# A decoder layer on eight cores: the transposes and the output projection of the mixer in two halves

**Profile.** How to read it: one execution, slowest core, us unless ns; L and a number is a source line. 1 busy time by engine, 2 the same in 40 slices (tenths; PEclk the granted TensorE clock), 3 DMA queues, 4 the chain that set the end, 5 groups by cost and what they waited for, 6 DMA issues and landing times.

```text
span 1311.7 us, 16312 instructions; the slowest of 8 cores (1298.6 to 1311.7 us)
## 1 busy us (share of the span) xinstructions
PE 996.4 (76%) x5588; PEld 502.9 (38%) x5588; DVE 433.1 (33%) x702; ACT 372.1 (28%) x712; POOL 218.4 (17%) x321
## 2 busy tenths in 40 slices
PE   0176468768767753993998979988899869997894
PEld 0033234434434422551444434443444435444551
DVE  0445237437536322002223143322332143313412
ACT  0213242342432422332241043311422133203212
POOL 3100131232321224002001101201012011201202
PEclk9996568678768675556899989989999999988997
DMA  9980375555326332001945314633336333642560
GB/s 178 238 152 1 40 107 65 54 54 65 41 25 70 35 33 45 1 1 41 244 149 152 118 43 129 194 105 127 104 106 184 127 98 118 204 166 98 192 245 33
DMA packets 47597, 137.12 MB, mean 105 GB/s; under 512 B 8045, under 2 KB 27373, under 8 KB 37228
## 3 DMA queue, kind: packets, MB, share of 16 engines
q1 hardware_dynamic: 19884, 108.29, 26.9%
q0 software_dynamic: 27632, 27.79, 18.1%
HBM read 154.39 MB, written 28.44 MB: 139 GB/s over the span
## 4 chain that ended last, share of the span: by engine, by line
PE 66%; DVE 11%; issue 7%; ACT 7%; DMA 5%; POOL 2%; SPq 1%; DVEq 0%; ACTq 0%; POOLq 0%
PE ps L1047 18%; PE ps L1017 16%; PE ps L810 7%; PE ps L540 6%; PE ps L1091 5%; PE ps L456 3%; PE ps L450 3%; PE ps L214 3%; DMA ang<-pos 2%; PE ps L459 2%; DVE ffbuf L1064 2%; DVE catT L220 1%; DVE sA L600 1%; DVE hT L969 1%; PE ps L1104 1%
## 5 line engine op out<-in xcount | busy, mean ns | idle before, releaser
L1017 PE MATMUL ps<-hT,ring 128*128 128x512 bf16 (+2 forms) x1280 | 257.0, 362 | 39.4 <-ACT hr L1022 32.3
L1047 PE MATMUL ps<-ring,h1T 128*128 128x512 bf16 x1088 | 244.0, 387 | 2.1 <-DMA ring<-scr_dn 2.1
L1017 PEld LDWEIGHTS ps<-hT,ring 128*128 128x128 bf16 x1280 | 128.3, 101 | 163.0 <-issue 58.3
L1047 PEld LDWEIGHTS ps<-ring,h1T 128*128 128x128 bf16 x1088 | 107.9, 100 | 135.2 <-issue 13.1
L1024 DVE TENSOR_TENSOR h1T<-hr 128x512 bf16<-128x512 bf16 (+2 forms) x160 | 86.5, 548 | 169.2 <-ACT hr L1022 169.0
L1022 ACT ACTIVATE hr<-ps 128x512 bf16<-128x512 f32 (+2 forms) x160 | 84.2, 532 | 179.5 <-PE ps L1017 149.7
L810 PE MATMUL ps<-wo,catT 128*128 128x512 bf16 x272 | 98.5, 542 | 20.8 <-DVE catT L220 17.8
L203 POOL TENSOR_SCALAR stat<-stat 128x1 f32<-128x1 f32 (+1 forms) x86 | 18.6, 216 | 548.4 <-ACT junk L789 230.2
L1056 DVE COPY ffbuf<-ps 128x512 f32<-128x512 f32 x34 | 23.5, 692 | 213.8 <-ACT junk L1054 213.8
L214 PE MATMUL ps<-ident_b,xn 128*128 128x128 bf16 x280 | 26.0, 248 | 82.6 <-POOL stat L203 54.3
L540 PE MATMUL ps<-hT,wi 128*128 128x512 bf16 (+1 forms) x448 | 81.3, 344 | 9.6 <-DVE rt L522 5.4
(11 more groups left out here) (171 smaller groups left out, 1142.4 us busy)
## 6 DMA issues: line engine op xcount, KB each, us to landing
ring<-scr_up SPq DMA_DIRECT2D x40, 1024.0 KB, 6.5
ring<-scr_dn SPq DMA_DIRECT2D x40, 1024.0 KB, 5.8
xall<-xin SPq DMA_DIRECT2D x17, 512.0 KB, 20.8
y<-xall SPq DMA_DIRECT2D x17, 512.0 KB, 3.8
scr_up<-w_up POOLq DMA_DIRECT2D x8, 1024.0 KB, 23.4
scr_dn<-w_down POOLq DMA_DIRECT2D x8, 1024.0 KB, 13.0
wi<-w_in POOLq DMA_DIRECT2D x8, 352.0 KB, 23.6
wo<-w_out POOLq DMA_DIRECT2D x2, 1024.0 KB, 46.9
```

Of the source, the lines that this page charges most:

```text
L1017: last = e.matmul(ps[:, bank, 0:N], lhsT=buf[:, k, mi * 128:(mi + 1) * 128], rhs=hT2[:, k, 0:N], start=(k == 0), stop=(k == 7))
L1047: last = e.matmul(ps[:, ti, :], lhsT=h1T[:, cb * 8 + ci, ti * 128:(ti + 1) * 128], rhs=buf[:, ci, :], start=(cb == 0 and ci == 0), stop=(c ...
```

**Timings so far.**

| what | value |
|---|---|
| timed runs | 1311.11 and 1415.71 us, median 1363.41 us |
| the profiled execution's own time | 1313.23 us |
| its span (core 3; all cores 1298.6 to 1311.7) | 1311.7 us |
| TensorE matmuls busy | 996.4 us, 76% |
| VectorE busy | 433.1 us, 33% |
| ScalarE busy | 372.1 us, 28% |
| GpSimd busy | 218.4 us, 17% |
| mean granted TensorE clock | 0.836 |
| mix matmuls, busy | 98.5 us for 272 |
| transposes of cat, idle of TensorE before them | 49.6 us, ended by the write of cat |

**Task.**

```python
h = rmsnorm(x, g_pre_mix)
proj = h @ w_in                       # q, k, v (attention) and u (pooling)
...
attn = prompt_attention(q, k, v, sinks)          # window 128, 512 columns
pooled = pool_mix(u_ext, pos, pool_w, pool_scale) # 512 columns
mix = jnp.concatenate([rmsnorm(attn, g_attn), rmsnorm(pooled, g_pool)], axis=-1) @ w_out
x = x + rmsnorm(mix, g_post_mix)
hf = rmsnorm(x, g_pre_mlp)
ff = jnp.square(jax.nn.relu(hf @ w_up)) @ w_down
x = x + rmsnorm(ff, g_post_mlp)
gate = jax.nn.sigmoid(x @ w_ple_gate + b_ple_gate)
x = x + gate * (pe @ w_ple)
```

**Change tried.**

`cat` and `catT` get a name for each half. The four transposes of the first half go to bank 7, those of the second to bank 6 (where the pooling result was, which the second write of `cat` reads). VectorE evicts each bank by itself, and the mix is recorded as two blocks of eight matmuls: both output banks over contraction blocks 0 to 3, then both over 4 to 7. The two other places that use `cat` as a buffer name both halves.

```diff
         def S2cat(ti):
             s0 = s2slot[ti]
             ACT(lambda e, s0=s0: e.activation(out=cat[:, 0:512], in_=attn_f[:], func=AF.Copy, scale=stat[:, s0:s0 + 1]),
-                r=["attn_f", ("st", s0)], w=["cat"])
+                r=["attn_f", ("st", s0)], w=[("cat", 0)])
             ACT(lambda e, s0=s0: e.activation(out=cat[:, 512:1024], in_=ps[:, 6, :], func=AF.Copy,
-                                              scale=stat[:, s0 + 1:s0 + 2]), r=[("ps", 6), ("st", s0)], w=["cat"])
+                                              scale=stat[:, s0 + 1:s0 + 2]), r=[("ps", 6), ("st", s0)], w=[("cat", 1)])
 
         def S2b(ti, t):
-            transposes8(cat, "cat", 7, catT[:], "catT", gain_ap=gcol[:, 16:24].unsqueeze(2))
+            for h in range(2):
+                bank = 7 - h
+                bt = ps[:, bank, :].bitcast(BF16)
+
+                def f(e, h=h, bt=bt):
+                    last = None
+                    for k in range(4):
+                        kk = h * 4 + k
+                        last = e.transpose(out=bt[:, k * 128:(k + 1) * 128], in_=cat[:, kk * 128:(kk + 1) * 128],
+                                           identity=ident_b[:])
+                    return last
+                PE(f, r=[("cat", h), "ident_b"], w=[("ps", bank)])
+            for h in range(2):
+                bank = 7 - h
+                btv = ps[:, bank, :].bitcast(BF16)[:, 0:512].rearrange("p (k t) -> p k t", k=4)
+                DVE(lambda e, h=h, btv=btv: e.tensor_tensor(
+                    out=catT[:, h * 4:(h + 1) * 4, :], in0=btv,
+                    in1=gcol[:, 16 + h * 4:20 + h * 4].unsqueeze(2).broadcast_to([128, 4, 128]), op=ALU.mult),
+                    r=[("ps", bank), "gcol"], w=[("catT", h)])
 
         def S3(ti, t):
             ob0 = 2 + 2 * (ti % 2)
 
-            def fmix(e):
-                last = None
-                for n_ in range(2):
-                    for k in range(8):
-                        last = e.matmul(ps[:, ob0 + n_, :], lhsT=catT[:, k, :], rhs=wo[:, k, n_ * 512:(n_ + 1) * 512],
-                                        start=(k == 0), stop=(k == 7))
-                return last
-            PE(fmix, r=["catT", ("wo", 0), ("wo", 4)], w=[("ps", ob0), ("ps", ob0 + 1)])
+            for h in range(2):
+                def fmix(e, h=h):
+                    last = None
+                    for n_ in range(2):
+                        for k in range(h * 4, h * 4 + 4):
+                            last = e.matmul(ps[:, ob0 + n_, :], lhsT=catT[:, k, :], rhs=wo[:, k, n_ * 512:(n_ + 1) * 512],
+                                            start=(k == 0), stop=(k == 7), skip_group_check=True)
+                    return last
+                PE(fmix, r=[("catT", h), ("wo", 0), ("wo", 4)], w=[("ps", ob0), ("ps", ob0 + 1)])
```

More of the change, by code:

```diff
@@ L281, in build_nc @@
     DMA_SP(pwf, pool_w[:, :, :], "d_misc", w=["attn_f"])
-    DMA_SP(pscale_b, pool_scale.partition_broadcast(128), "d_misc", w=["cat"])
+    DMA_SP(pscale_b, pool_scale.partition_broadcast(128), "d_misc", w=[("cat", 0), ("cat", 1)])
     DMA_SP(esink[:], sinks.partition_broadcast(128), "d_misc", w=["esink"])
@@ L323, in build_nc @@
     DVE(lambda e: e.tensor_tensor(out=pw[:], in0=pwf, in1=pscale_b.rearrange("p (g d) -> p g d", g=4),
-                                  op=ALU.mult), r=["attn_f", "cat"], w=["pw"])
+                                  op=ALU.mult), r=["attn_f", ("cat", 0), ("cat", 1)], w=["pw"])
     ACT(lambda e: e.activation(out=esink[:], in_=esink[:], func=AF.Exp), r=["esink"], w=["esink"])
```

**Forecast.** No engine is full: one serial loop per tile bounds the kernel's first half. 14 x 1.83 + 3 x 0.3 = 26.5 us took 1311.1 to 1284.6 us; 2 to 3 us for the clock gave 1282 us, range 1266 to 1298.

**After the run.** Run time went down by 2.3%.

| | before | after |
|---|---|---|
| median of the timed runs | 1311.09 us | 1281.75 us |
| slowest core of the profiled execution | 1311.7 us | 1277.8 us |
| median span of the 8 cores in it | 1304.6 us | 1275.7 us |
| TensorE matmuls busy (core 3, whose records are complete in both traces) | 996.4 us | 991.9 us |
| mean granted clock, by core | 0.835 to 0.841 | 0.846 to 0.851 |

The change makes the kernel faster: the ratio of the times is 0.9773, 95% interval 0.9758 to 0.9788, or 29.3 us between the medians. In some executions one die ran some per cent longer at a lower granted clock: medians count them, ratios leave them out, and where a median would hang on one, the times of the others are given in its place.

What follows compares the result with a forecast made beforehand.

Steps and rivals of the forecast that it cites:

- The size of the saving per tile: Between cat and the mix: mix starts 0.8 us after cat is complete, not 2.63, saving 1.83 us on 14 tiles.
- The three tiles: Last tile of the first three groups: next tile's transposes precede the mix and wait for xn; 0.3 us saved each.
- The clock in the mix: In the mix, mostly at 1.2 GHz: one idle gap gone, the clock may rise a little earlier, 2 to 3 us.
- The way to the other side: Behind an earlier mix, the 2.3 us attention stretch also runs at the low level: 32 us more on 14 tiles, 1317 us.

**Why the prediction was right.**

The kernel went from 1311.09 to 1281.75 us (ratio 0.9773, 0.9758 to 0.9788); 1282 us had been forecast.

- **The main cause** is the shorter serial path from `cat` to the mix. From the start of the first write of `cat` (ScalarE writes it in two halves) to the first mix matmul it was 4.14 us and is 2.44 us in the 14 of 17 tiles where the mix waits for VectorE, and 5.60 and 5.21 us in the other three: 14 x 1.70 + 3 x 0.39 = 25.0 of the 28.9 us by which the median span of the cores fell. The parts of the kernel outside this path and the mix took 1132.0 and 1132.4 us.
- **Both splits are needed for it.** With the mix alone made to wait for both halves again, the path went back to 3.04 us and the time to 1290.0 us, a ratio of 0.9836 to the kernel before; with the transposes made to wait for all of `cat` again, to 3.20 us and a ratio of 0.9826. So either of them keeps more than half of the gain: the path is still 1.10 and 0.94 us shorter than before, and in the second the mixes also fell to 88.1 us in the sum. The times fit the path less well than the ratios suggest: the median span of the cores rose by only 4.9 and 4.2 us over the kernel after, where the path grew by 8.4 and 11.5, and 3.7 and 1.9 us of the difference lie outside the path and the mix, unexplained.
- **The size of the saving per tile** was forecast at 1.83 us and measured at 1.70. The forecast had the four transposes and the eviction of the first half fit beside the second write of `cat`, and the second four transposes release the mix, 0.8 us after `cat` is complete. That overlap did not come, nor could it by the forecast's own figures: 0.52 + 0.65 us do not fit into the 0.78 us between the ends of the two writes. In one tile of the kernel after, `cat` is complete at 242.72, the eviction of the first half ends at 243.79 and the mix starts at 243.93, so this eviction releases it. The figure was close all the same, by luck: with three issues of 0.14 us the path through the first half, as forecast, is 1.59 us from the end of the first write, which is 0.81 us after `cat` is complete. What it cost in the end are the sizes: four transposes take 0.60 us, not 0.52, and the half eviction 0.70, not 0.65 (0.69 in most tiles). The mix starts 1.15 us after `cat` is complete; with the second write at its old time it was 0.95.
- **A wait that the forecast overlooked** did no harm. Before, the second write of `cat` also waited for the end of the first, since both wrote one name; it now ends 0.20 us earlier. With that wait put back alone, the kernel took 1280.0 us (0.9768 of before, against 0.9773), and the mix of the 14 tiles started as early: there the second half of `cat` is not on the path.
- **The three tiles** with the next tile's transposes ahead of the mix were allowed 0.3 us each, and saved 0.39. About half of it is that the second write of `cat` comes earlier: with its wait on the first put back, these tiles took 5.42 us, where they take 5.21.
- **The clock in the mix** was allowed 2 to 3 us and gave 4.4: the 17 mixes took 97.9 us and take 93.5. The mix begins at 1.2 GHz (0.50 granted just ahead of it, in every tile of every core) and 2.4 GHz came 3.9 us after its start, on average, where it was 4.5. This is the clock and not the new order of the matmuls: the kernel before with that order alone took 0.9995 of its time and 98.1 us in the mixes. The Trainium skill says, in "TensorE: Matmul & The Clock Gate", Part 1, that the throttled state is the default and activity releases it; the run with eight unread transposes ahead of the mix, told next, agrees (15.8 us less in the mixes).
- **The clock could have been the main cause**, and was not: the change took 4.4 us from it and 25.0 from the path. In the kernel before, with the idle gap ahead of the mix filled by eight unread transposes, the path stayed at 4.14 us, the mixes fell from 97.9 to 82.1 us and the time to 1296.5 us. So a busier TensorE there is worth some 14 us by itself.
- **The way to the other side** that was named, the low level reaching into the attention stretch behind an earlier mix, did not happen: that stretch (248.59 to 250.94 us in the trace) is at 1.00, as it was, and in every tile of every core the 2.3 us behind the mix have 0.98 or more.

That the sum came so close owes something to luck, with two small errors of opposite sign: 1.5 us too much in the path (26.5 against 25.0), and some 2 us too little for the clock.

What stays open is why the mixes are faster (88.1 us) when the transposes wait for all of `cat` than after the change (93.5). The clock records have the rise 6.5 and 6.4 us after the first write of `cat` begins (8.7 in the kernel before), while the mix starts 0.76 us later in the former: starting the transposes earlier hardly brought the rise forward, so more of the mix falls before it. Why the rise didn't follow was not tried, and no run filled the gap that the kernel after still has ahead of the mix.

**What to carry to other kernels.**

Where a chain of waits shows a producer in two writes, then transposes, one eviction and matmuls in series, giving each half its own dependency name and PSUM bank is worth, per pass, about the second write, half the transposes and half the eviction (here 0.70 + 0.43 + 0.54 = 1.67 us by the rows of the two chains, and 1.70 measured). Count the path through the first half to its own end (here its eviction released the mix) as well as the path through the second, and take the later. Multiply by the passes in which that wait really ends last: here 14 of 17.

And where matmuls run just behind an idle gap, look at the granted clock of both stretches before counting: closing waits and keeping TensorE busy are two separate gains. In the kernel before, the second was had with otherwise unread work; whether it adds to the first was not run.

**What the runs showed of the hardware that was not expected.**

- Eight unread transposes per tile, put into 1.4 us of idle time ahead of the mix, shortened the kernel before by 13.7 us (1310.14 to 1296.46 us, ratio 0.9899) with the mix starting no earlier (4.14 us after the first write of `cat` both times): the granted clock reached 1.00 after 2.4 us of the mix, on average, where it had taken 4.5.
- Two ScalarE writes in a row start 0.62 us apart without a wait between them and 0.81 us apart with one, each recorded for about 0.7 us; the run that put back this wait alone has the 0.81 too.
- A VectorE eviction of 512 columns from PSUM took 0.69 us and one of 1024 took 1.23 us: the two halves of one tile overlap in the records (the second starts 0.61 us after the first), so that the pair takes 1.29 us from start to end, 0.06 more than the one.
